# Last block of a two-block network: the product with values moved ahead of the step's projection pieces, and the transposes of queries and keys spread

**Profiler page.** How to read it: one execution, slowest core, us unless ns; L and a number is a source line. 1 busy time by engine, 2 the same in 40 slices (tenths; PEclk the granted TensorE clock), 3 DMA queues, 4 the chain that set the end, 5 groups by cost and what they waited for, 6 DMA issues and landing times.

```text
span 2256.3 us, 49244 instructions
## 1 busy us (share of the span) xinstructions
PE 2200.5 (98%) x21684; PEld 1628.3 (72%) x21684; DVE 1019.4 (45%) x1950; ACT 490.6 (22%) x961; POOL 26.1 (1%) x66
## 2 busy tenths in 40 slices
PE   8999999999999999999999999999999999999999
PEld 6788747878668876677777777778777884545555
DVE  5755663777664665331122120211204353666763
ACT  3343321111125332110000000000002342223433
POOL 2000000000000000000000000000000000000000
PEclk9999999999999999999999999999999999999999
DMA  9553256578533333549999999999994222443340
GB/s 386 203 211 137 96 204 233 221 302 329 212 131 131 138 124 115 205 173 405 390 403 395 401 396 408 395 396 403 408 417 153 100 94 94 167 151 130 113 150 20
DMA packets 75531, 538.03 MB, mean 238 GB/s; under 512 B 8552, under 2 KB 8560, under 8 KB 11440
## 3 DMA queue, kind: packets, MB, share of 16 engines
q1 hardware_dynamic: 72864, 526.14, 60.0%
q0 software_dynamic: 1360, 4.85, 0.6%
q10 hardware_dynamic: 1088, 3.81, 0.4%
HBM read 529.91 MB, written 4.85 MB: 237 GB/s over the span
## 4 chain that ended last, share of the span: by engine, by line
PE 94%; DVE 3%; ACT 2%; issue 1%; DMA 0%; DVEq 0%; ACTq 0%; SPq 0%
PE ps L980 21%; PE ps L1131 12%; PE ps L493 9%; PE ps L537 7%; PE ps L1004 7%; PE ps L914 6%; PE ps L504 5%; PE ps L1012 4%; PE ps L803 4%; PE ps L931 3%; PE ps L1153 2%; PE ps L828 2%; PE ps L1263 2%; PE ps L581 2%; PE ps L1426 1%
## 5 line engine op out<-in xcount | busy, mean ns | idle before, releaser
L980 PEld LDWEIGHTS ps<-hT,ring 128*64 128x64 f32 x11264 | 474.9, 138 | 45.2 <-issue 41.3
L980 PE MATMUL ps<-hT,ring 128*64 128x96 f32 x11264 | 485.1, 247 | 5.8 <-DVEq L2914 3.7
L2112 DVE TENSOR_TENSOR RA<-ps,RA 128x192 f32<-128x192 f32 (+3 forms) x138 | 52.5, 380 | 603.7 <-PE ps L980 542.2
L1654 ACT ACTIVATE RA<-ps 128x192 f32<-128x192 f32 (+4 forms) x195 | 77.3, 396 | 1052.6 <-PE ps L980 581.2
L493 PE MATMUL ps<-ring,hT 128*128 128x256 f32 x960 | 213.3, 381 | 0.0
L493 PEld LDWEIGHTS ps<-ring,hT 128*128 128x128 f32 x960 | 180.3, 190 | 25.5 <-issue 1.5
L1004 PE MATMUL ps<-ring,RA 128*64 128x512 f32 x704 | 167.7, 594 | 0.3 <-issue 0.3
L537 PE MATMUL ps<-ring,hT 128*128 128x256 f32 x704 | 161.7, 385 | 2.0 <-DVE hT L2112 1.7
L537 PEld LDWEIGHTS ps<-ring,hT 128*128 128x128 f32 x704 | 133.6, 193 | 21.9 <-issue 2.2
L2112 DVE TENSOR_TENSOR ring<-ring 128x1024 f32<-128x1024 f32 (+3 forms) x111 | 118.4, 1066 | 25.0 <-ACT ring L1654 21.6
L504 PE MATMUL ps<-hT,ring 128*128 128x256 f32 (+1 forms) x640 | 129.0, 360 | 0.1
(11 more groups left out here) (384 smaller groups left out, 2548.4 us busy)
## 6 DMA issues: line engine op xcount, KB each, us to landing
ring<-stream SPq DMA_DIRECT2D x497, 1024.0 KB, 8.8
slots_scratch<-YT ACTq DMA_DIRECT2D x7, 384.0 KB, 8.3
x_rows<-x SPq DMA_DIRECT2D x2, 512.0 KB, 12.1
gates_row<-bgate SPq DMA_DIRECT2D x1, 1024.0 KB, 17.7
QT<-bgate SPq DMA_DIRECT2D x1, 1024.0 KB, 19.7
rows_scratch<-RB ACTq DMA_DIRECT2D x2, 512.0 KB, 5.0
out<-x_rows SPq DMA_DIRECT2D x2, 512.0 KB, 2.7
rowt<-rows SPq DMA_DIRECT2D x1, 460.0 KB, 14.5
```

Source lines behind the costliest of these rows:

```text
L980: m = pe.matmul(ps[64 * j:64 * (j + 1), b, c * CAP:(c + 1) * CAP], ring[:, s, k * UC + c * P + 64 * j:k * UC + c * P + 64 * (j + 1)], hT[: ...
L1654: return nc.scalar.activation(out, in_, func, **kw)
L2112: link(v.tensor_tensor(out, a, b, op), c)
```

**Starting point.**

| what | value |
|---|---|
| median of 3 runs | 2256.89 us (2254.56 to 2260.72) |
| the profiled execution's own time | 2258.15 us |
| its span | 2256.3 us |
| TensorE (PE) busy | 2200.5 us, 98% of the span |
| weight loads (PEld) | 1628.3 us, 72% |
| VectorE (DVE) busy | 1019.4 us, 45% |
| ScalarE (ACT) busy | 490.6 us, 22% |
| granted TensorE clock | 0.994 |
| chain that ended last | PE 94%, DVE 3%, ACT 2%, issue 1% |

**Task.**

```python
proj = h @ w_in                       # q, k, v of 3 groups, and a gate
q = apply_partial_rotary(rms_norm(qkv[:, :, 0], ...), cos, sin)   # k likewise
...
s = jnp.einsum('znqhd,znkhd->znhqk', qb, _band(kb)) * scale
s = jnp.where(mask, s, -jnp.inf)
lse = jax.nn.logsumexp(s, axis=-1)
p = jnp.exp(s - lse[..., None])
o = jnp.einsum('znhqk,znkhd->znqhd', p, _band(vb))
...
wts = jax.nn.softmax(jnp.stack(lses, axis=0), axis=0)
o = jnp.einsum('gbsh,gbshd->bshd', wts, jnp.stack(outs, axis=0))
...
x = x + (o * jax.nn.silu(gate)) @ w_out
```

**Change tried.**

`wide_half` takes a dictionary of what to do ahead of which k, in place of one function that is called in the middle. In `attention` for the grouped layer the product of the last pair is issued at the top of every even step, ahead of that step's pieces, wide halves or output part; before, it stood behind the first piece, behind the wide half, or behind the output part. At steps 6 and 7, and once ahead of the attention, one set of transposes stands ahead of the wide half, one ahead of its k = 1 and one ahead of its k = 3; before, two stood ahead of it and one ahead of k = 2. At the end the last product stands ahead of the output part of column block 6.

```diff
@@ wide_half
                 for k in range(kh * KH, (kh + 1) * KH):
-                    if between and k % KH == KH // 2:
-                        between()
+                    if between and k % KH in between:
+                        between[k % KH]()
@@ attention
                         if produced:
                             taken_by("dve", *produced.pop(0))
+                        if groups > 1 and n % 2 == 0 and (n or qd):
+                            product_of_two(*((qd, n - 2) if n else (qd - 1, len(ATT) - 2)))
                         if not last_one:
                             if groups > 1 and n >= TURN_STEP - 1:
-                                turn(qd + 1, n - TURN_STEP + 1, (0, 1))
-                                item(qd + 1, steps[n][0], lambda: turn(qd + 1, n - TURN_STEP + 1, (2,)))
-                                if n % 2 == 0:
-                                    product_of_two(qd, n - 2)
+                                turn(qd + 1, n - TURN_STEP + 1, (0,))
+                                item(qd + 1, steps[n][0], {1: lambda: turn(qd + 1, n - TURN_STEP + 1, (1,)),
+                                                           3: lambda: turn(qd + 1, n - TURN_STEP + 1, (2,))})
                             elif groups > 1:
-                                for i, it in enumerate(steps[n]):
+                                for it in steps[n]:
                                     item(qd + 1, it)
-                                    if i == 0 and n % 2 == 0 and (n or qd):
-                                        product_of_two(*((qd, n - 2) if n else (qd - 1, len(ATT) - 2)))
@@
-                        if groups > 1 and last_one and n % 2 == 0:
-                            product_of_two(*((qd, n - 2) if n else (qd - 1, len(ATT) - 2)))
                         pe.wait_ge(*from_act.more())
@@
                     out_part(0, (1,), (4, 5))
+                    product_of_two(QUADS - 1, len(ATT) - 2)
                     columns_known(QUADS - 1, len(ATT) - 4)
                     out_part(0, (0, 1), (6,))
-                    product_of_two(QUADS - 1, len(ATT) - 2)
                     columns_known(QUADS - 1, len(ATT) - 2)
@@ dsw
-                    turn(0, kh, (0, 1))
-                    wide_half(("dsw", 0, "wide"), 1, kh, True, lambda: turn(0, kh, (2,)))
+                    turn(0, kh, (0,))
+                    wide_half(("dsw", 0, "wide"), 1, kh, True, {1: lambda: turn(0, kh, (1,)), 3: lambda: turn(0, kh, (2,))})
```

**Effect.** Run time stayed within half a per cent, up by 0.33%.

The changed kernel takes 2263.81 us (median of 7 runs, 2262.60 to 2266.42) against 2256.89 us before (7 runs, 2254.01 to 2260.72). The ratio is 1.0033, with a 95% interval of 1.0023 to 1.0043: slower by 6.9 us. The profiled execution took 2266.42 us, with a span of 2264.7 us.

A forecast was written before the change was run, and what follows sets the result against it. The prediction took TensorE to bound the last block, waiting only 5.0 us there, so new waits are paid in full. Its terms came to +5.5 us, lowered to +4.6, giving 2261.5 us, range 2256 to 2266.

The forecast's parts named there:

- likeliest case: Whole kernel: time within 0.3% of the kernel before, chance 0.71.
- the slower one: Whole kernel: slower than the kernel before by over 0.3%, chance 0.24.
- the exposed copy: Last block, even steps: product right behind the transposes waits for ScalarE's copy, 0.6 or 0.75 each for the first row tile.
- Steps 2 and 4 of three quads: Products at n = 2 and 4 in three quads start later: 6 x 0.6 = 3.6 us added.
- a change of tile shape: At the moved products: one drain, about 0.1 us (0.1 to 0.2 in the last quad), hides in the wait.
- The last quad: Its products wait for the copy: 0.75 + 0.75 + 0.55 = 2.0 us added.
- Step 6: n = 6: wait of 1.15 stays, later waits of 0.3 go; zero to 0.3 each, 0.3 us together.
- the copy of the weights: n = 0, three times: the scores cover most of this copy; 0.3 us together.
- The end: Output columns 6 cover VectorE's work behind the last product: minus 0.7 us.
- noise and hidden drains: Allowance on the whole sum for noise and partly hidden drains: total lowered from +5.5 to +4.6 us.

**Why the time came out in the range, but past its likeliest case.**

The last layer's attention goes through four quads of four heads, each in eight steps. At the end of a step TensorE transposes the step's weights, and ScalarE copies them for the product with the values, which comes at every even step. Pieces of the next quad's projection, or in the last quad parts of the output projection, fill the steps. The turned sets are the transposes of the next quad's queries and keys, three sets at each of the steps 6 and 7. The change moved the product to the top of its step, and spread these sets between the matmuls. The stretch of time told here as the last block runs from the first transposes of queries and keys ahead of the attention to the end: 290.97 us before, 298.80 changed.

The forecast was 2261.5 us, between 2256 and 2266, with most of the chance (0.71) on a difference within 0.3%. The measured 2263.81 lies in the range, 0.33% (0.23 to 0.43) above the kernel before. The likeliest of the three cases, no difference, did not come, but the slower one, which had 0.24; the size was put too low, by about 2.3 us.

**The main cause.** The product of a pair with the values stands right behind the transposes of the pair's second weights, and reads ScalarE's copy of them. With nothing in between, TensorE waits for the copy: 11.0 us in all ahead of products, in the last block of the changed kernel, where the kernel before had no such wait and 5.0 us of others. About 5.0 of the 11.0 lie at the steps 6, in the place of 3.4 of the old waits, and cost almost nothing more; the rest is new. With the product moved and all else as before, the kernel took 2264.77 us, 1.0045 of the kernel before, and its last block was 7.30 us longer. With the product put one k (0.86 us of matmuls) behind the transposes, wherever a piece or an output part follows, it took 2257.39 us against the changed kernel's 2263.81, and the steps 2 and 4 of the first three quads fell back from 12.23 and 8.80 to the 11.54 and 8.11 of the kernel before. With each copy done twice, these steps grew by 0.42 each and the product still started 0.15 behind the copy's end.

**The mechanism was named rightly.** The prediction took the exposed copy as the loss and said that every new wait on TensorE, which waits for others 5.0 us only in the last block, is paid in full. Both held for the product.

**Steps 2 and 4 of three quads, said 3.6, measured 4.1.** The prediction let 0.05 pass between the end of the copy and the product, which no row of its own gave; it is 0.14 to 0.15 in every case read. That is the 0.09 by which each of six was short. The 0.1 that it took off for a change of tile shape is borne out: TensorE's next work starts 1.01 behind the transposes in place of 0.22, which is 0.79 later, and the step grew by 0.69. The Trainium skill, "Perfetto Trace Analysis", section "Tensor Engine Instruction (MATMUL, LD_WEIGHTS)", has the reported start of a matmul as the start of its data prefetch, behind the semaphore's wait and a move to the execution queue; a gap of this kind between a copy's end and the next start agrees with it, and the 0.15 is this trace's.

**The last quad, said 2.0, measured 2.8.** Here the copy takes 0.60 at the steps 2 and 4, and with a single output part in the step the new place of the product saves no change of tile shape. The prediction took 0.1 to 0.2 off for a change of tile shape that would hide in the wait. At its step 2 there was nothing to take off: the product took 1.28 before and 1.27 after, the output part of eight records 3.53 before and after, and the whole 1.01 from transposes to product was added, where 0.75 was said. Its step 6 was also taken too low, 0.80 against 0.55.

**Step 6, said 0 to 0.3 in each quad, measured nothing.** It was right that the wait of 1.15 for a free bank is not won: the product meets the same copy, which ScalarE starts only after two other copies of 1.21 us together, and waits 1.67 for it, and the spread sets behind it wait for nothing. Steps 6 and 7 took 13.69 in place of 13.72. Shown apart, spreading the sets alone took 1.38 off these steps, and the moved product used it up.

**The step that was missed: the late copy of the last turned set.** The prediction gave the new places of the turned sets no price outside steps 6 and 7. The third set now stands one k ahead of the step's end in place of two, and the next scores need its copy. Ahead of the attention this cost 0.95 (a wait of 0.36 and slower score matmuls behind it). At the steps 0 of the three later quads another 0.95 came, where 0.3 was said for the copy of the weights: the scores start no later there, but their sixteen small matmuls took 1.07, 0.93 and 0.82 us in place of 0.46, 0.46 and 0.67 (in the last quad they are 128 elements wide). With the sets alone spread the same 0.95 came ahead of the attention, and 0.68, 0.56 and 0.24 at the steps 0; with the product alone moved the steps 0 together changed by less than 0.1. So this part belongs to the sets. What in the chip makes these matmuls slower stays open.

**The end, said 0.7 less, measured 0.76 less.** The last product now stands ahead of an output part that covers VectorE's work behind it; the wait of 0.7 for it is gone.

**Two sums.** The prediction's terms came to 5.5 and it then took 0.9 off for noise and hidden drains, to 4.6. The trace shows 7.8 in the last block and the medians 6.9. The 0.9 had no row behind it, and the missed 0.95 ahead of the attention and the 0.65 at steps 0 are most of the 2.3 between 5.5 and 7.8.

**What to carry to other kernels.**

- Work that reads another engine's copy must stand behind the transposes by more than the copy and its hand-over: here 0.48 to 0.69 from the start of the transposes until an idle ScalarE starts, 0.38 to 0.60 for the copy, and 0.15 until TensorE starts again. One k of the next piece (0.86 us) was enough for the copy of 0.38; behind that of 0.60 it left 0.15 uncovered. Nothing in between cost 0.7 to 1.0 us each time at the steps 2 and 4.
- A wait that a reordering seems to remove may only pass to the next reader of the same copy. Ask what the engine is late for, not which instruction was waiting. The same holds for the last of several sets: pushing one later took away waits for a bank and cost more than half of that again at the readers of its copy.
- A loss need not show as a wait. Here 1.5 us of it came as longer busy time of the same matmuls, and only distances from step to step showed where.
- Where the view of the waits names two engines for the same instruction, look at which end keeps a constant distance to its start.

**What the runs showed of the hardware.**

- From the end of ScalarE's copy to the start of the waiting matmul 0.14 to 0.15 us passed at the steps 2, 4 and 6 that were read, with one copy or two, also where the view named VectorE, and also behind one k of other work where it named no wait.
- Sixteen small score matmuls (64 rows, 64 columns of weights, 64 elements) took 0.46 us where the copy they need had ended 1.02 ahead of the scores, 0.58 and 0.74 where it had ended 0.58 ahead, and 0.93 to 1.09 where it had ended 0.14 to 0.16 ahead, with the granted clock at 1.00. A time of 1.07 is about 63 ns from one to the next, where 0.46 is 25, with a wait shown ahead of the scores (0.36) or with none. Why was not tried.
- With the copies doubled TensorE stood idle for 2.30 us at step 6, and in two of three quads its granted clock fell to 0.50, the lower of its levels (1.2 in place of 2.4 GHz), for about 3 us; the steps 6 and 7 were about 1.6 us longer there than in the remaining quad, where it did not fall. At the 1.67 of the changed kernel it stayed at 1.00 in all three. The Trainium skill, "TensorE: Matmul & The Clock Gate", section "What's actually happening", says that a block of the chip sets the array's clock by how busy the engine has been recently. A fall behind the longest waits agrees with it; that one of three equal waits had none is this trace's. The changed kernel's own loss holds nothing of this: its clock is 1.00 over the whole stretch.
